# RWKV-7 layer: the samples' hv and w products placed behind level 4's second half and the mean

**Trace summary.** How to read it: one execution, slowest core, us unless ns; L and a number is a source line. 1 busy time by engine, 2 the same in 40 slices (tenths; PEclk the granted TensorE clock), 3 DMA queues, 4 the chain that set the end, 5 groups by cost and what they waited for, 6 DMA issues and landing times.

```text
span 3236.4 us, 79831 instructions
## 1 busy us (share of the span) xinstructions
PE 3105.9 (96%) x34084; PEld 2944.0 (91%) x34084; DVE 1776.8 (55%) x2950; ACT 1100.3 (34%) x1825; POOL 131.1 (4%) x247
## 2 busy tenths in 40 slices
PE   7999999999999999997999988999999999899998
PEld 7998899999887999997997776999999988899998
DVE  5777643445666543445547886643445767743343
ACT  3222322223555322222336665322223323322222
POOL 0000000001222000000000000000000000000000
PEclk9999999999999999999999999999999999999999
DMA  3222222223443222222220000322222222222222
GB/s 128 98 87 74 83 87 91 85 92 102 134 127 111 85 85 91 85 93 74 71 68 11 21 23 17 95 88 91 85 93 83 87 86 92 69 90 95 77 95 72
DMA packets 104589, 268.94 MB, mean 83 GB/s; under 512 B 12802, under 2 KB 45954, under 8 KB 104146
## 3 DMA queue, kind: packets, MB, share of 16 engines
q1 hardware_dynamic: 91346, 228.54, 22.0%
q0 software_dynamic: 13056, 37.64, 3.5%
HBM read 247.61 MB, written 18.52 MB: 82 GB/s over the span
## 4 chain that ended last, share of the span: by engine, by line
PE 86%; DVE 7%; ACT 3%; DVEq 2%; issue 1%; DMA 0%; SPq 0%; ACTq 0%
PE ps L639 73%; PE ps L1104 3%; PE ps L1082 1%; PE ps L720 1%; DVE arena_r L2051 1%; DVEq L2649 1%; PE ps L937 1%; PE ps L1114 1%; PE ps L778 1%; PE ps L961 1%; PE ps L801 1%; DVE arena L2499 1%; PE ps L786 0%; DVE arena L2586 0%; DVE rstd L2020 0%
## 5 line engine op out<-in xcount | busy, mean ns | idle before, releaser
L639 PE MATMUL ps<-arena_r 128*128 128x272 f32 x11136 | 1496.4, 293 | 53.7 <-DVE arena_r L2505 15.2
L639 PEld LDWEIGHTS ps<-arena_r 128*128 128x128 f32 x11136 | 1428.5, 190 | 98.1 <-issue 55.3
L639 PE MATMUL ps<-hb_r,arena_r 128*128 128x272 f32 x8448 | 1064.0, 288 | 0.3 <-DVE hb_r L2044 0.3
L639 PEld LDWEIGHTS ps<-hb_r,arena_r 128*128 128x128 f32 x8448 | 1061.8, 188 | 1.1 <-DVE hb_r L2044 0.8
L1518 ACT ACTIVATE arena_r<-ring 128x1024 fp32r<-128x1024 f32 (+1 forms) x240 | 275.4, 1147 | 918.7 <-PE ps L639 918.7
L2070 DVE TENSOR_TENSOR arena_r<-ring,arena_r 128x1024 fp32r<-128x1024 f32 (+1 forms) x240 | 319.8, 1332 | 145.2 <-ACT arena_r L1518 145.2
L2116 DVE TENSOR_TENSOR arena<-ps,rstd 128x544 f32<-128x544 f32 x88 | 63.8, 725 | 294.1 <-PE ps L639 294.1
L2137 DVE TENSOR_TENSOR x<-x,ps 128x544 f32<-128x544 f32 x64 | 46.2, 721 | 294.1 <-PE ps L639 294.1
L1500 ACT ACTIVATE arena_r<-ring 128x1024 fp32r<-128x1024 f32 x80 | 84.6, 1057 | 133.0 <-PE ps L639 128.9
L1104 PEld LDWEIGHTS ps<-arena 64*64 64x64 f32 x4096 | 96.9, 142 | 31.7 <-ACT arena L1830 10.9
L1565 ACT ACTIVATE arena_r<-arena 128x544 f32 (+1 forms) x88 | 58.0, 659 | 196.4 <-DVE arena L2121 196.4
(11 more groups left out here) (407 smaller groups left out, 2776.7 us busy)
## 6 DMA issues: line engine op xcount, KB each, us to landing
ring<-in_w_up SPq DMA_DIRECT2D x176, 512.0 KB, 3.4
ring<-in_w_mix SPq DMA_DIRECT2D x112, 512.0 KB, 3.5
ring<-in_w_down SPq DMA_DIRECT2D x64, 704.0 KB, 4.1
arena<-in_hg_s POOLq DMA_DIRECT2D x16, 512.0 KB, 3.7
out_hg_so<-arena POOLq DMA_DIRECT2D x16, 512.0 KB, 2.9
ring<-in_w_hgout SPq DMA_DIRECT2D x16, 512.0 KB, 3.4
arena<-in_cache_k SPq DMA_DIRECT2D x128, 64.0 KB, 1.9
arena<-in_cache_v POOLq DMA_DIRECT2D x128, 64.0 KB, 2.3
```

What stands on the lines that cost most here:

```text
L639: mm = pe.matmul(PS[:, 2 * a + hf, 0:HALF], part[:, ws], rhs[:, o:o + HALF], start=start and n == 0, stop=stop and n == 2)
```

**Timings so far.**

- median of 3 runs: 3242.8 us (3238.14 to 3243.2)
- the profiled execution, its span: 3237.95 us, 3236.4 us
- granted clock of TensorE, mean: 0.985
- busy: TensorE, VectorE, ScalarE: 96%, 55%, 34% of the span
- chain that ended last: TensorE 86%, VectorE 7%, ScalarE 3%
- the eight RWKV pairs: about 1690 to 2000 us of the span

**Task.**

```python
def step(S, inp):                      # S: [value 64, key 64] per head, 16 heads
    rt, wt, kt, vt, kkt, at = inp
    sk = jnp.einsum('bhij,bhj->bhi', S, kkt)
    S = (S * wt[:, :, None, :] - sk[..., None] * (kkt * at)[:, :, None, :]
         + vt[..., None] * kt[:, :, None, :])
    return S, jnp.einsum('bhij,bhj->bhi', S, rt)
S, o = lax.scan(step, S0, xs)          # xs: the tokens of the prompt or of a sample
mu = jnp.mean(o, axis=-1, keepdims=True)
var = jnp.mean(jnp.square(o - mu), axis=-1, keepdims=True)
o = (o - mu) * lax.rsqrt(var + RW_GN_EPS)
```

**Patch.** On TensorE, `sample_hw(h)` moves from its place between `sample_inverse_2(h)` and `level_2(4)` to behind `level_2(4)` and the `mean` of the pair before. On ScalarE, the copies of `sample_hw` move from ahead of the copies of level 4 to behind them. VectorE's list is as it was, and no instruction is added or taken away.

```diff
                     level(4).then_inc(S("rw_y_mm"), 1)
                     sample_inverse_2(h)
-                    sample_hw(h)
                     level_2(4)
                     if former:
                         mean(g)
+                    sample_hw(h)
                     level(5, (6, rw_zkt, rw_vtm, False)).then_inc(S("rw_y_mm"), 1)
                     if former:
                         gates(g)
@@ ScalarE
                     level(h, 3)
                     if more:
                         rate(n, 0)
+                    level(h, 4)
                     sample_hw(h)
-                    level(h, 4)
                     if more:
                         exps(n)
                     act.wait_ge(S("rw_y_mm"), INV * h + INV)
```

**Forecast.** A chain of short steps bounds each pair, no engine full. Six pairs at 1.4 us (8.4), first 0.9, last 0.5 make 9.8 us, less one or two in TensorE's gaps: 8.5 us slower, 3251.3 us, range 3245.5 to 3255.5.

**After the run.** The edit hardly moved the run time (+0.31%).

| | before | after |
|---|---|---|
| median of 10 runs each | 3241.31 us (3236.99 to 3244.5) | 3250.61 us (3245.74 to 3255.71) |
| ratio after / before | | 1.0031, 95% interval 1.0023 to 1.0039 |
| the profiled execution, its span | 3237.95 us, 3236.4 us | 3255.71 us, 3254.1 us |
| granted clock of TensorE, mean | 0.985 | 0.98 |

The change makes the kernel slower by 9.3 us in the medians; by the interval the loss is between 7.5 and 12.6 us of 3241.3. The profiled execution of after is the longest of its ten, so the two spans differ by more, 17.7 us. What the two traces say of one pair is therefore read from offsets inside the pair and not from the spans.

What follows compares the result with a forecast made beforehand.

Steps and rivals of the forecast that it cites:

- Both were free where they stood: Samples' products on TensorE and their copies on ScalarE, old place: both fell in waiting time, so moving them away gains nothing.
- The table load for the exponentials starts 1.4 us later: ScalarE, behind the mean: products end near 1874.0, copies near 1874.95, so the exponentials' table load starts 1.4 us later.
- The delay reaches the products behind level 5: TensorE waits for ScalarE's level 5 copy six times in eight pairs, so the delay reaches later products and VectorE's second half.
- The sum: Over the eight pairs: 8.4 us, about 0.9 and about 0.5 make 9.8, less one or two, leaving 8.5 us.
- The first pair: The pair without a mean: claimed to lose about 0.9 us.
- TensorE's gaps of slow issue: Idle gaps in TensorE's issue, claimed to take up an estimated one or two us of the 9.8 us delay.
- the slack further down: VectorE's long reciprocal and TensorE's issue gaps absorb ScalarE's delay, giving 3245 us; chance of within 0.2%: 0.25.
- The last pair: The pair without exponentials: claimed to lose about 0.5 us, for the products alone.

**Why the prediction was right.**

The prediction said 3251.3 us, slower by 8.5; it measured 3250.61, slower by 9.3. The main cause is the one that it named: ScalarE's four small copies, and its wait for the products that they read, moved out of an idle time and into the chain that leads over the exponentials to ScalarE's copy of level 5, the last of the five steps in which a triangular matrix is inverted. In six of the eight pairs this chain is 1.36 us late behind level 5, 8.2 us in all.

**Both were free where they stood.** Right. Before the change TensorE made the samples' two products while VectorE made its masked pick of level 4, and ScalarE copied them while it waited for level 4. After it, TensorE idles 1.23 us in the old place, and the pick ends no earlier. Nothing was won.

**The table load for the exponentials starts 1.4 us later.** Right. From the samples' second inverse product, which stands ahead of all that moved, to the table load it is 5.18 us instead of 3.81, in all six pairs that have both a mean and exponentials. The runs split these 1.37 us: with ScalarE's order changed alone it was 4.58 and the kernel took 3244.83 us, 1.0016 of before; with the whole change but the products made ahead of the mean it was also 4.58, and the kernel took 3244.85 us. So 0.77 us are the copies and 0.60 us the wait for the products behind the mean. The copies had been put at 0.89, their time in the old place; behind level 4's copies, whose end they overlap, they add a little less.

**The delay reaches the products behind level 5.** Right. TensorE's six waits for ScalarE's copy of level 5 grew from 3.0 to 8.7 us in all; the copy that follows those products starts 10.95 us after the second inverse product, 9.59 before. The proof that it is ScalarE's doing: with the four copies given to VectorE, and TensorE's order exactly that of the change, this came back to 9.59 us and the kernel to 1.0008 of before (0.9997 to 1.0018). TensorE's own delay, 0.47 us at level 5, disappears in the time that TensorE waited for ScalarE in any case, 0.56 us in the pair of before that was read.

**The sum.** Two terms were off and cancelled, which is luck. The first pair was to lose 0.9 us; its table load does come 0.75 us later, but the copy behind level 5's products starts after 10.87 us in both traces, because in that pair TensorE is what is waited for. And one or two microseconds were to disappear in TensorE's gaps of slow issue. Only about 0.5 us does: TensorE's product with the state (L1275), which stands behind these gaps and VectorE's long reciprocal, starts 1.35 to 1.37 us later in four of the six pairs, and 1.10 and 1.15 later in the other two (in the first of these a gap shrinks from 0.63 to 0.37 us). So the slack further down, by which the prediction allowed for 3245 us, hardly helped. The last pair loses 0.44 us, put at 0.5. The direct loss is so 7.7 us in the six pairs, nothing in the first and 0.44 in the last, 8.1 us of 9.3 measured in the medians.

**What is not settled.** Whether the longer pairs also draw more time at TensorE's lower clock. The profiled execution of after loses 14.0 us over the seven steps from pair to pair, of which 7.7 are the direct loss; the rest is nearly all in three pairs whose ends ran at the full clock in the profiled execution of before and in part at half of it in that of after. But the kernel with the copies on VectorE, whose pairs have the old offsets, was profiled at the same low mean clock of 0.98. By the medians 1.2 us is left for this cause, by the interval up to 4.5. The clocks of the single runs point to a small share: a line through the 29 runs of before that were timed beside the experiments gives 1.7 us for each 0.001 of mean clock, and at their own clocks the ten runs of after (mean 0.983) lie 9.9 us above that line. This is an estimate, since those runs of before were timed at another time than the change. What makes up the rest above 8.1 us stays open.

**What to carry to other kernels.**

Work that an engine did while it had to wait anyway cost nothing here; before moving such work, read at its new place what each engine that takes part in it is doing there, the one that copies the result out included: here that engine's list, not TensorE's, set the loss. Where two delays meet at a join, only the later one counts: 0.47 us on TensorE was hidden behind 1.37 us on ScalarE, and came to nothing when ScalarE's was taken away. To find the engine at fault, move each engine's half of a change alone, or hand its part to an engine that is idle there. Read then where the wait falls, and not the time alone: TensorE's half alone cost 18 us, twice the whole change, because ScalarE's copies, left in their old place, waited 4.53 us for the products and held up level 4.

**What the runs showed of the hardware.**

The same place in the pair runs at one of two clocks in different pairs of one execution. Two pairs of before by their timeline, where TensorE makes the state's product:

```profile
1853.09 1.97 PE L1275 MATMUL ps<-h,arena 64*64 64x512 f32 x4 [0.75 <-DVE h L2628]
1934.23 1.08 PE L1275 MATMUL ps<-h,arena 64*64 64x512 f32 x4 [1.19 <-DVE h L2628]
```

And the granted clock around them (window, us, busy time of TensorE and its instructions, clock, DMA share, GB/s):

```profile
1847.00:1848.00 1.00, 0.20 (x3) 1.00 0.00 0
1850.00:1851.00 1.00, 1.00 (x30) 0.53 0.00 0
1853.09:1854.59 1.50, 1.50 (x4) 0.50 0.05 11
1934.23:1935.73 1.50, 1.50 (x26) 1.00 0.04 11
```

A clock of 0.50 is 1.2 GHz, 1.00 is 2.4 GHz. In the first of the two pairs TensorE had been busy for 0.20 us between 1847 and 1848, and the clock fell just after 1850; in the second it held, though TensorE had idled 1.19 us just before. Both pairs reach this product 23.56 us after their L1223, and the first then takes 40.21 us to the next pair's L1223, the second 38.54; so this spell of the lower clock cost 1.67 us. Over the stretch of the eight pairs (1690 to 2035 us) the mean clock was 0.94 in the profiled execution of before and 0.91 in that of after. The times of one kernel spread by more than this change costs and go with the mean clock: the 29 runs of before, timed beside the experiments, lie between 3233.05 us (0.987) and 3246.34 us (0.979).

The table load takes 1.28 us each time, and the first exponential starts 0.01 us behind its end (1884.33 + 1.28 = 1885.61, and it starts at 1885.62 in the chain of after). The Trainium skill, "ScalarE: Activation LUTs", section "What ACT_TABLE_LOAD costs", gives about 1283 ns for the load, which agrees, and a drain of about 1380 ns beside it, which no interval here shows: the copy ahead of the load ends 0.02 us before it starts.
